# Turning x and the probabilities on TensorE instead of by DMA, with the copies shared by VectorE and ScalarE

**Profiler page.** One profiled execution on the slowest core, in us unless ns is written; L12 is line 12 of the kernel. 1 busy time (PEld: TensorE's weight loads), 2 busy tenths in 40 slices (PEclk: granted clock), 3 DMA queues, 4 the chain that ended last, 5 costly groups with the idle time before them and its releaser, 6 DMA issues. The chain is left out here.

```text
span 1555.4 us, 24275 instructions; the slowest of 8 cores (1533.0 to 1555.4 us)
## 1 busy us (share of the span) xinstructions
PE 1143.3 (74%) x6838; PEld 548.5 (35%) x6838; DVE 693.0 (45%) x1389; ACT 544.5 (35%) x1179; POOL 436.9 (28%) x680
## 2 busy tenths in 40 slices
PE   1557787777773563239595959639999999999997
PEld 0224453222221332214242424324444444444443
DVE  0234444666764311002434242524666666636655
ACT  0113332343332222023535253524555555522111
POOL 1323333343433652121515142332222222100000
PEclk9778989889886785569797978868999999999999
DMA  9998764555664999896302020015665644123331
GB/s 160 146 157 169 160 158 114 104 107 107 106 109 90 126 139 150 106 209 103 108 1 95 14 75 15 28 44 56 82 78 64 77 42 41 15 69 118 117 115 67
DMA packets 277170, 149.38 MB, mean 96 GB/s; under 512 B 198022, under 2 KB 258674, under 8 KB 276978
## 3 DMA queue, kind: packets, MB, share of 16 engines
q0 software_dynamic: 111120, 64.70, 31.1%
q1 hardware_dynamic: 165922, 83.14, 24.2%
HBM read 141.09 MB, written 28.10 MB: 109 GB/s over the span
## 5 line engine op out<-in xcount | busy, mean ns | idle before, releaser
L1564 PE MATMUL psum<-arena 128*128 128x512 bf16 (+1 forms) x1760 | 316.6, 343 | 0.0
L582 PE MATMUL psum<-arena 128*128 128x512 bf16 (+3 forms) x952 | 237.3, 393 | 57.3 <-DMA arena<-arena 41.1
L1564 PEld LDWEIGHTS psum<-arena 128*128 128x128 bf16 x1760 | 148.6, 98 | 167.9 <-issue 3.0
L1581 PE MATMUL psum<-arena 128*128 128x512 bf16 (+1 forms) x748 | 164.8, 383 | 4.3 <-DVE arena L1661 3.3
L582 PEld LDWEIGHTS psum<-arena 128*128 128x128 bf16 (+1 forms) x952 | 99.3, 121 | 143.5 <-issue 105.5
L1673 DVE SCALAR_TENSOR_TENSOR arena<-arena 128x512 f32<-128x512 f32 x88 | 66.2, 752 | 128.0 <-ACT arena L1636 119.1
L1387 DVE TENSOR_TENSOR arena<-psum,arena 128x512 f32<-128x512 f32 (+1 forms) x80 | 44.6, 594 | 164.9 <-PE psum L1285 154.6
L1581 PEld LDWEIGHTS psum<-arena 128*128 128x128 bf16 (+1 forms) x748 | 74.1, 99 | 94.0 <-issue 8.7
L637 PE MATMUL psum<-arena 128*128 128x65 bf16 (+1 forms) x548 | 32.2, 202 | 101.1 <-DMA arena<-arena 93.3
L777 DVE TENSOR_REDUCE arena<-psum 128x2 f32<-128x512 f32 (+1 forms) x160 | 90.3, 605 | 32.4 <-PE psum L610 31.9
L710 DVE TENSOR_TENSOR arena<-psum,arena 128x512 f32<-128x512 f32 (+3 forms) x85 | 51.9, 610 | 116.7 <-PE psum L582 103.6
(11 more groups left out here) (195 smaller groups left out, 1629.9 us busy)
## 6 DMA issues: line engine op xcount, KB each, us to landing
arena<-cb POOLq DMA_DIRECT2D x64, 256.0 KB, 13.3
arena<-wup POOLq DMA_DIRECT2D x44, 256.0 KB, 5.1
arena<-xp SPq DMA_DIRECT2D x16, 512.0 KB, 3.9
h_scr<-arena POOLq DMA_DIRECT2D x16, 512.0 KB, 3.0
arena<-h_scr SPq DMA_DIRECT2D x16, 512.0 KB, 4.3
y_p<-arena SPq DMA_DIRECT2D x16, 512.0 KB, 2.9
arena<-wdn POOLq DMA_DIRECT2D x11, 512.0 KB, 7.8
cb_p<-arena SPq DMA_DIRECT2D x21, 256.0 KB, 2.5
```

Source lines behind the costliest of these rows:

```text
L582: ins = pe.matmul(bank((0, 1, 6)[pc["i"] % 3], pc["n"], 0, 0, pc["ntok"]), pc["x"](kc), pc["W"][:, kc, pc["c0"]:pc["c0"] + pc["n"]], start ...
L1564: ins = pe.matmul(bank(2 * (c % 4) + part, TT_), wu[j % 3][:, kc, part * 128:(part + 1) * 128], hTv[:, kc, t0:t0 + TT_], start=(kc == 0), ...
L1581: ins = pe.matmul(bank(b0 + hf, 512, 0, 0, n), gT[:, j, s0:s0 + n], Wd[:, j, hf * 512:(hf + 1) * 512], start=(j == 0), stop=(j == NJ - 1))
```

**Starting point.**

| what | value |
|---|---|
| time, median of 3 runs | 1558.22 us (1553.38 to 1662.63) |
| the profiled execution, its time and span | 1556.94 us, 1555.4 us |
| busy over the span | PE 74%, PEld 35%, DVE 45%, ACT 35%, POOL 28% |
| mean granted clock of TensorE, by core | 0.860 to 0.874 |
| projection matmuls, L582, x952 | 237.3 us busy, mean 393 ns |
| probabilities times values, L637, x548 | 32.2 us busy, 101.1 us idle before, 93.3 of them until a DMA |
| L728 DVE copy psum to SBUF 128x260, x32 | 409 to 431 ns, first start 74.2, last 250.4 us |
| L784 DVE sink operation, x32 (two in three local steps) | first start 266.7, last 491.0 us |
| L1628 ACT copy psum to SBUF 128x512 | mean 587 ns |
| DMA transposes between 60 and 140 us, x30 | median 5.8 us from issue to landing |
| DMA transposes between 240 and 480 us, x139 | median 2.5 us from issue to landing |

**Reference program.**

```python
def _prompt_mixer(x, w_in, ...):               # x: [2048, 1024] per core
    qa, ka, va, qb, kb, vb, ga, gb = _project(x, w_in)       # x @ w_in, split
    qa, ka, qb, kb = _rope(...)
    s = _band_scores(qa, ka, 128); p = _sink_softmax(s, sink)   # branch A
    oa = _band_values(p, va)
    for g, (win, dil) in enumerate(((128, 1), (512, 4), (2048, 16))):
        qg, kg, vg = (_stride_split(z[:, :, hs], dil) for z in (qb, kb, vb))
        p, lse = _softmax_lse(_band_scores(qg, kg, win // dil))
        outs.append(_stride_merge(_band_values(p, vg), n, dil))
    ob = _combine_groups(outs, lses)           # branch B: three groups merged
    return _merge(oa, ob, ga, gb, ...)
# then: the same for the sample tokens against their caches, layer norm,
# and a gated convolutional feed-forward part with a second layer norm
```

**Patch.** x is turned by TensorE: eight transposes of 128 columns into a bank, which ScalarE copies to xT; a tile is a piece of the list of projections and takes the next bank. The probabilities of a pair are turned by TensorE at the start of step s + 2 into bank 6; VectorE copies them to SBUF for the pairs of the two strided groups, ScalarE for the local ones. The projections have two banks in turn instead of three. The denominators of the local group come from the column of ones in the values instead of ScalarE's accumulator; VectorE copies that result as it is, and GpSimd merges all three groups and writes the output (before, VectorE did a third of the product and the last sum). P and PTt have two buffers instead of three, mrg three instead of two.

```diff
+    def turn_piece(tb, step):
+        pieces.append(dict(step=step, tb=tb, rope_n=0, v=True, ...))
+    for tb in range(4):
+        turn_piece(tb, -1)
...
+        if i <= NB - 4:
+            turn_piece(4 + i, i)
 SyncE:
-                sp.dma_start_transpose(out=xT[:, 0:8, tb * 128:tb * 128 + n], in_=xst[tb % 4][0:n, 0, :])
...
-                    sp.wait_ge(a_ex, 2 * i + 2)
-                    if i >= 3:
-                        sp.wait_ge(p_pv, i - 2)
-                    sp.dma_start_transpose(out=PTt[i % 3][:, 0:4 * nk, :], in_=P[i % 3][:, 0:4 * nk, :].rearrange("p a b -> p (a b)")).then_inc(d_pt[i % 3], 16)
 GpSimd:
-                    pool.wait_ge(d_xt[tb % 4], 16 * (tb // 4))
+                    pool.wait_ge(p_pj, x_piece[tb - 4] + 1)
...
+                    pool.tensor_tensor(out=Um[...], in0=mrg_of(j)[:, :, 0:260]..., in1=c3[b][:, :, :]..., op=MUL)
+                    pool.tensor_tensor(out=Us[:, 0, :], in0=Um[:, 0, :], in1=Um[:, 1, :], op=ADD)
+                    pool.tensor_tensor(out=Ob[(i - 32) % 6][:, 0, :], in0=Us[:, 0, :], in1=Um[:, 2, :], op=ADD)
 TensorE:
-                    if pc["i"] >= 3:
-                        pe.wait_ge(v_rp, n_rp[pc["i"] - 2])
-                        pe.wait_ge(a_v, n_v[pc["i"] - 2])
+                    pe.wait_ge(a_v, n_v[x_piece[pc["xneed"]] + 1])
+                    if pc["i"] >= 2:
+                        pe.wait_ge(v_rp, n_rp[pc["i"] - 1])
+                        pe.wait_ge(a_v, n_v[pc["i"] - 1])
...
+            def turn_x(pc):
+                pe.wait_ge(d_xs[tb % 4], 16 * (tb // 4 + 1))
...
+                for c in range(8):
+                    ins = pe.transpose(bank_bf(pc["i"] % 2)[:, c * 128:c * 128 + n], xst[tb % 4][0:n, 0, c * 128:(c + 1) * 128], idb[0:n, 0:n])
+                ins.then_inc(p_pj, 1)
...
+                pr = pair_at.get(s - 2)
+                if pr:
+                    pe.wait_ge(a_ex, 2 * i + 2)
+                    if i:
+                        copied(pe, i - 1)
+                    for q in range(4 * nk):
+                        ins = pe.transpose(bank_bf(6)[:, q * 128:(q + 1) * 128], P[i % 2][:, q, :], idb[:, :])
+                    ins.then_inc(p_tp, 1)
...
-                    pe.wait_ge(d_pt[i % 3], 16 * (i // 3 + 1))
+                    copied(pe, i)
 ScalarE:
+                if pr and pr["i"] >= 32:
+                    act.wait_ge(p_tp, i + 1)
+                    act.copy(out=PTt[i % 2]..., in_=bank_bf(6)[:, 0:512 * nk]).then_inc(a_pt, 1)
...
+                act.copy(out=xT[:, 0:8, tb * 128:tb * 128 + n], in_=bank_bf(pc["i"] % 2)...).then_inc(a_v, 1)
 VectorE:
+                if pr and pr["g"] == "0":
+                    dve.tensor_copy(out=mrg_of(pr["job"])[:, 2, 0:260], in_=bank(7, 260)).then_inc(v_u0, 1)
...
+                if pr and pr["i"] < 32:
+                    dve.wait_ge(p_tp, i + 1)
+                    dve.tensor_copy(out=PTt[i % 2]..., in_=bank_bf(6)[:, 0:512 * nk]).then_inc(v_pt, 1)
```

**Effect.** Change in run time: -5.7%.

The changed kernel takes 1469.71 us (median of 4 runs, 1466.78 to 1471.17), the kernel before 1558.22 us beside it: ratio 0.9433, 95% interval 0.9398 to 0.9468, about 88 us or 5.7% faster. The profiled execution of the changed kernel took 1471.17 us, with a span of 1469.6 us. Some runs of every kernel fall into a slower state, in which cores of one die or of both show a lower clock, and all times and ratios here are of the other runs, which are two of four for the experiment called late and one of four for the one called plain_act.

A forecast was written before the change was run, and what follows sets the result against it. It took the prompt stage to be held by TensorE's waits for turned x and probabilities, with DMA engines saturated up to 140 us. Gains 12 + 22 + 14 = 48 us; 1558 - 48 = 1510 us, range 1482 to 1545.

The forecast's parts named there:

- The start-up term: Start of the prompt stage: x turns no longer compete with the weight loads, estimated gain 12 us.
- The term of the strided steps: Prompt stage, 31 strided steps averaging 5.68 us: both kinds of DMA transfer go, 0.7 us gained each, 22 us.
- The term of the local steps: Local-group stretch of the prompt stage, 48 steps averaging 4.8 us: 0.3 us gained each, 14 us.
- undisturbed step: Later prompt-stage step, shown by two attention rows 4.41 us apart; predicted to keep near 4.2 us after the change.
- The costs put back: Prompt-stage steps: eight transposes about 0.5 us, handover 0.2, ScalarE's copy about 1.05, VectorE's strided copy some 0.65.
- The way to the slower side: Prompt stage: TensorE waits in turn for every copy, 0.5 us in some 85 steps, 1600 us; chance of slower 0.07.

The follow-up runs named there:

- late: The kernel before with TensorE's product of probabilities and values, and what follows it, one step later, all transfers unchanged: 1519.0 and 1522.1 us.
- plain_act: The kernel before with all plain transfers of the stage's loop issued by ScalarE instead of SyncE, every turn left where it was: 1563.5 us.

**Why the prediction was wrong, point by point.**

**The outcome.** 48 us were predicted (1510 us, range 1482 to 1545) and 88 us measured (1469.7 us). The direction was right, and the size a little over half.

**The main cause** is that TensorE no longer stands at the product of probabilities and values until a DMA transpose lands. That transpose was issued by SyncE after ScalarE's exponentials and had to land within a step or so, while TensorE walks its program in order. With every transfer left on the DMA engines and only the product moved one step later, the kernel took 1519.0 and 1522.1 us against 1551.0, and TensorE's wait for the transfer shrank from 30.8 to 3.2 us in 170. With x turned by DMA again in the changed kernel, so that the probabilities, their copies and the merge on GpSimd were left, the gain was 57 of the 88 us (ratio 0.9634). With x alone on TensorE it was 25 us (0.984).

**Why the turn came late** is SyncE's queue. From 270 to 440 us of the kernel before, SyncE's issues took 139.3 us, the gaps of 0.15 us between them 12.3, and for most of the rest, 15.2 us, it stood until GpSimd had the rotated queries and keys, whose turn it issues ahead of that of the probabilities. Each turn of probabilities began to be issued 1.5 to 6.7 us after its exponentials had ended, 4.1 us in the median, against 2.6 us from issue to landing. Two tiny transfers more per pair in this queue cost the kernel before 35 us and the changed one, which has one turn a step less there, nothing.

**The start-up term, 12 us, was right.** The first strided copy came 11.7 us earlier, at 60.6 us, and x alone gave all of it.

**The term of the strided steps was mis-sized**: 0.7 us in each of 31 steps, 22 us, against 38.7 us, 1.25 us a step. I had put the gain in the main on freeing the DMA engines of the x turns; with x alone on TensorE these steps gained only 8.0 us, with x turned by DMA again in the changed kernel 28.2 us. The step that failed is the price of the turned probabilities in the strided steps. It was there to be read in the timeline: one product at 110.21 us had stood 4.16 us for its transfer, and single issues of SyncE took up to 4.5 us around it.

**The term of the local steps was mis-sized**: 0.3 us in each of 48 steps, 14 us, against 34.6 us over 46 steps, 0.75 us each. For an undisturbed step the account was good: 4.2 us predicted, 4.12 measured, where two products stood 4.41 us apart before. The step that failed is what was booked as the gain: half of the 0.6 us between the mean step before, taken as 4.8 us (4.85 by the right count of steps), and the 4.2 us expected after. The mean step before holds the late transfers and the lower clock; after the change nearly every step is an undisturbed one, 4.10 us on average. The gain is the mean before less the undisturbed step after, and both figures were at hand.

**What was left out: TensorE's clock.** The granted clock of the local steps rose from 0.90 to 1.00, so that they ran at the upper level, 2.4 GHz, all the time, and that of the strided steps from 0.88 to 0.99. The projections show it, 358 instead of 393 ns on average. They kept TensorE busy for 202.8 instead of 237.3 us; with the 39 that are missing from the later trace counted like the others, I estimate 26 us less. The new transposes add 46.7 and 13.1 us. But the clock alone is not the cause. With sixteen extra matmuls ahead of each wait the kernel before had a clock of 0.99 in the local steps and gained 5.9 us of the 34.6 there; SyncE's queue was nearly full still, with issues for 147.8 of 170 us. The Trainium skill, TensorE: Matmul & The Clock Gate, section HAM oscillation, tells of a kernel in which waits for DMA pulled TensorE to the lower clock again and again; the trace agrees on the direction, and the run with the extra matmuls shows how little the clock was worth here while the wait stayed. How much of the 88 us it gives once the wait is gone isn't separated.

**The costs put back were priced well.** Eight transposes took 0.61 us (0.5 predicted), ScalarE's copy of 1024 elements a mean of 1014 ns (1.05 us predicted), VectorE's copy in the strided steps 683 ns for 1024 elements and 412 ns for 512 (0.65 us predicted). TensorE's remaining wait is at those transposes, for ScalarE's exponentials, at most 1.2 us at a time.

**The way to the slower side did not come about.** Transposes in its queue and two projection banks instead of three were to make TensorE wait for every copy. Between 211 and 385 us its program had this order of waits, the largest first:

```profile
PE psum L604 <- ACT arena L668: 24.2, 27, 1.2
PE psum L576 <- issue: 1.6, 8, 0.2
PE psum L652 <- ACT arena L685: 0.5, 2, 0.3
```

The waits for copies are 0.5 us in all there.

**What stays open.** In the strided steps of the kernel before, the share of SyncE's queue and that of the time to landing are not separated. Issuing all plain transfers from ScalarE instead gained nothing as a whole, 1563.5 us in a single run; there SyncE stood 34.6 us for GpSimd's rotated queries and keys from 270 to 440 us, and why GpSimd had them later was not looked into. The last 6 us, 88 less 25 and 57, are within the intervals of these three numbers. What the merge on GpSimd gives by itself is not known. Why the local steps gained 7.1 us when x alone was turned on TensorE is not explained either.

**What to carry to other kernels.**

A transfer between two engines costs an in-order engine not its duration but what is left of it when the engine arrives. To price its removal, take the mean step before and the undisturbed step after, not the wait that one typical step shows; the late steps and the lower clock behind them belong to the same wait. Before such a change is built, moving the consumer one step later is a cheap try: here it gave about 30 us (1519.0 and 1522.1 against 1551.0), a third of the gain, with no new work for any engine. And a queue of DMA transposes on one engine has a price per issue, 1.2 us here, which is to be added up per step as for any engine, together with what the engine waits for ahead of the transfer that matters.

**What the runs showed of the hardware that was not expected.**

SyncE mostly spent 1.1 to 1.2 us on issuing one DMA transpose of 128 x 128 to 128 x 1024 elements (mean 1.25 us from 270 to 440 us of the kernel before), and 0.3 to 0.5 us on a plain transfer, in the local steps with a DMA share of 0.59; between 95 and 140 us, at a share of 1.14, single issues took up to 4.5 us, a plain one of 4.37 us among them. So the queue behind them stood too while the DMA engines were saturated.

Extra matmuls made a kernel slightly faster: sixteen per pair, 1545.3 us against 1551.4 us, ratio 0.9964 (0.9938 to 0.999), with the local clock at 0.99.

Eight transposes of 128 x 128 bf16 took 0.61 us in a stretch with a granted clock of 1.00, and 1.01 us in the stage's tail at 0.50.
